# A transformer layer on eight cores: compression blocks read from PSUM, and two products in plain float32

**Trace summary.** The page is one execution under the profiler, slowest core; times in us unless marked ns, Lnnn a source line. Parts: engine busy times, 40 slices in busy tenths (PEclk is TensorE's granted clock), DMA queues, the critical chain, the costliest instruction groups (busy, mean ns, idle before and its releaser), DMA issues.

```text
span 313.7 us, 4397 instructions; the slowest of 8 cores (312.0 to 313.7 us)
## 1 busy us (share of the span) xinstructions
PE 293.2 (93%) x1581; PEld 246.0 (78%) x1581; DVE 260.8 (83%) x380; ACT 223.0 (71%) x340; POOL 61.3 (20%) x63
## 2 busy tenths in 40 slices
PE   7899975999999999999999999987999999999991
PEld 3688844999998887788887786765788888888891
DVE  2478999477986979999997999998999889889486
ACT  3565992195777698989689995925969779779430
POOL 4003297017011410793353000000000000000000
PEclk9999999899999999999999999997999999999997
DMA  7999798022794068403038999999999999999001
GB/s 140 313 326 334 247 294 258 7 67 73 217 330 187 0 181 297 195 0 136 0 134 262 252 361 336 338 337 335 337 345 332 345 341 334 337 338 338 28 2 67
DMA packets 12134, 71.39 MB, mean 228 GB/s; under 512 B 1424, under 2 KB 1696, under 8 KB 4944
## 3 DMA queue, kind: packets, MB, share of 16 engines
q1 hardware_dynamic: 11808, 70.36, 67.8%
q0 software_dynamic: 304, 0.74, 1.0%
HBM read 70.57 MB, written 0.52 MB: 227 GB/s over the span
## 4 chain that ended last, share of the span: by engine, by line
PE 68%; DVE 21%; DMA 5%; issue 2%; ACT 2%; POOL 1%; SPq 0%; DVEq 0%
PE ps L1246 50%; DVE w_lo L941 12%; PE ps L1435 4%; PE ps L1287 4%; PE ps L1422 4%; PE ps L1407 4%; DMA w_raw<-w_q 3%; DMA x_raw<-x_t 2%; DVE pt_lo L1077 1%; PE ps L1616 1%; DVE k_slc L949 1%; DVE kcs L995 1%; DVE kcs L994 1%; ACT k_slc L706 1%; DVE stats L1174 1%
## 5 line engine op out<-in xcount | busy, mean ns | idle before, releaser
L941 DVE TENSOR_TENSOR w_lo<-w_raw,w_hi 128x1024 fp32r<-128x1024 f32 (+3 forms) x130 | 149.3, 1196 | 12.3 <-ACT w_hi L699 11.6
L699 ACT ACTIVATE w_hi<-w_raw 128x1024 fp32r<-128x1024 f32 (+3 forms) x130 | 120.9, 986 | 10.1 <-DMA w_raw<-w_q 3.0
L1246 PE MATMUL ps<-w_hi,turned_hi 128*128 128x512 f32 (+1 forms) x88 | 33.4, 394 | 2.7 <-DVE w_lo L941 2.5
L1246 PE MATMUL ps<-w_lo,turned_hi 128*128 128x512 f32 (+1 forms) x88 | 32.1, 380 | 0.0
L1246 PE MATMUL ps<-w_hi,turned_lo 128*128 128x512 f32 (+1 forms) x88 | 32.0, 378 | 0.0
L1077 DVE TENSOR_TENSOR pt_lo<-ps,pt_hi 128x512 fp32r<-128x512 f32 (+1 forms) x32 | 21.2, 684 | 3.6 <-ACT pt_hi L805 3.4
L1246 PEld LDWEIGHTS ps<-w_hi,turned_hi 128*128 128x128 f32 x88 | 16.6, 192 | 7.0 <-issue 3.0
L1246 PE MATMUL ps<-w_hi,u_hi 128*128 128x256 f32 (+1 forms) x96 | 21.7, 321 | 0.2 <-DVE u_lo L1215 0.2
L1246 PE MATMUL ps<-w_lo,u_hi 128*128 128x256 f32 (+1 forms) x96 | 21.5, 319 | 0.0
L1246 PE MATMUL ps<-w_hi,u_lo 128*128 128x256 f32 (+1 forms) x96 | 21.5, 318 | 0.0
L1246 PE MATMUL ps<-w_hi,xh 128*128 128x256 f32 (+3 forms) x56 | 19.1, 341 | 2.4 <-DVE w_lo L941 2.4
(11 more groups left out here) (200 smaller groups left out, 651.3 us busy)
## 6 DMA issues: line engine op xcount, KB each, us to landing
w_raw<-w_up SPq DMA_DIRECT2D x16, 1024.0 KB, 22.4
w_raw<-w_down SPq DMA_DIRECT2D x16, 1024.0 KB, 23.5
w_raw<-w_gate SPq DMA_DIRECT2D x8, 1024.0 KB, 7.3
w_raw<-w_q SPq DMA_DIRECT2D x4, 1024.0 KB, 8.4
w_raw<-w_cmp_w SPq DMA_DIRECT2D x4, 1024.0 KB, 6.4
w_raw<-w_branch SPq DMA_DIRECT2D x4, 1024.0 KB, 5.7
w_raw<-w_out SPq DMA_DIRECT2D x4, 1024.0 KB, 13.7
x_raw<-x_t SPq DMA_DIRECT2D x7, 512.0 KB, 12.2
```

The source lines that it names most:

```text
L699: act.activation(hi_of(n)[:, tiles], unit(w_raw, RAW_SLOT, n)[:, tiles], ACT.Copy).then_inc(w_hi_ready, 1)
L941: dve.tensor_tensor(lo_of(n)[:, tiles], unit(w_raw, RAW_SLOT, n)[:, tiles], hi_of(n)[:, tiles], ALU.subtract).then_inc(w_lo_ready, 1)
L1246: done = pe.matmul(to, stat, moving[columns], start=first and n == 0, stop=last and n == 2)
```

**Old kernel.**

- time, three runs: 317.73 us median (316.69, 317.73, 327.22)
- profiled execution: 315.61 us, span of its slowest core 313.7 us
- granted TensorE clock, the eight cores: 0.982 to 0.994
- busy: TensorE, VectorE, ScalarE, GpSimd: 293.2, 260.8, 223.0, 61.3 us
- chain that ended last: TensorE 68%, VectorE 21%, DMA 5%
- weight splits, low parts (VectorE): 130, 149.3 us
- weight splits, high parts (ScalarE): 130, 120.9 us
- HBM read: 70.57 MB, 227 GB/s over the span

**Reference program.**

```python
q_a, kc, vc, ks, vs, kw, vw, g_a, q_b, k_b, v_b, gate_a, gate_b = jnp.split(u @ w_in, ...)
idx = jnp.arange(n_c)[:, None] * 16 + jnp.arange(32)[None, :]      # 63 overlapping blocks of 32 tokens
k_cmp = compress_blocks(kc[:, idx], pos_k, w1k, w2k)               # gelu((blocks + pos) @ w1) @ w2
v_cmp = compress_blocks(vc[:, idx], pos_v, w1v, w2v)
o_a = nsa_attention(...)                     # compressed, selected and window branches, gated
o_b = banded_attention(...)                  # window of 128, with sinks
merged = jax.nn.sigmoid(gate_a) * (o_a @ w_branch_a) + jax.nn.sigmoid(gate_b) * (o_b @ w_branch_b)
h = layer_norm(alpha * h + merged @ w_out)
ff = jnp.square(jax.nn.relu(h @ w_up)) @ w_down
h = layer_norm(alpha * h + ff)
```

**Patch.** The copies of the tokens and GpSimd's adds go; VectorE reads the tokens from PSUM, adds the positions and writes block order, even and odd tokens apart. The four output units and the two branch units of the second mixer are no longer split: their products are one float32 matmul each, with the unsplit stationary operand. The order of splits on ScalarE and VectorE moves: the first three up units are split ahead of the norm's statistics on VectorE. The output units are loaded ahead of the residual and the norm rows. Ten float32r filler matmuls ahead of the feed-forward part become three of float32.

```diff
-           + [(186, LATE + 2, LAST, LATE)] + [(at, U["out2"], LAST, U["out0"]) for at in (123, 139)])
+           + [(186, LATE + 2, LAST, LATE)] + [(at, U["up0"], LAST, U["out0"]) for at in (123, 139)])
+WHOLE = [n for n, (name, _, _) in enumerate(UNITS) if name.startswith("out") or name in ("branch2", "branch3")]
+SPLIT = [n for n in range(len(UNITS)) if n not in WHOLE]
...
+    def block_tokens(kind, g, parity):
+
+        rows = wide((KC_BANK, VC_BANK)[kind])[g * HEAD_DIM:(g + 1) * HEAD_DIM, :]
+        return bass.AP(tensor=rows.tensor, offset=rows.offset + parity,
+                       ap=[list(rows.ap[0]), [2, CT], [CMP_STRIDE, CB - 1]])
...
-        for n in range(U["kb"], LATE + 4):
+        for n in range(U["kb"], U["up0"]):
             load_unit(n)
...
-            for g in range(KV):
-                seq = kcs[KV * kind + g][:, :].rearrange("p (c t two) -> p two t c", t=CT // 2, two=2)
-                for late in range(2):
-                    tiles = slice(late * CT // 2, (late + 1) * CT // 2)
-                    pool.tensor_tensor(cx_raw[kind][:, tiles, g * CB:(g + 1) * CB - 1],
...
-        for name in ("kb", "q0", "q1"):
-            split(U[name])
-
-        act.wait_ge(unit_done, U["kb"])
-        for g in range(KV):
-            rows = slice(g * HEAD_DIM, (g + 1) * HEAD_DIM)
-            act.activation(kcs[g][0:HEAD_DIM, :], wide(KC_BANK)[rows, :], ACT.Copy).then_inc(kc_staged, 1)
-            act.activation(kcs[g][HEAD_DIM:P, 0:SEQ - 1], wide(KC_BANK)[rows, 1:SEQ], ACT.Copy).then_inc(kc_staged, 1)
-        for name in ("q2", "q3"):
+        for name in ("kb", "q0", "q1", "q2", "q3"):
             split(U[name])
...
-        split(U["out0"])
-        split(U["out1"])
...
-            act.activation(turned_hi[:, half * HT:(half + 1) * HT, :],
-                           ps[:, MT_BANK + half, :].rearrange("p (t q) -> p t q", t=HT), ACT.Copy).then_inc(mt_hi_ready, 1)
-            split(U[f"out{half + 2}"])
-        for name in ("up0", "up1", "up2"):
+            act.activation(turned[:, half * HT:(half + 1) * HT, :],
+                           ps[:, MT_BANK + half, :].rearrange("p (t q) -> p t q", t=HT), ACT.Copy).then_inc(mt_ready, 1)
+        for name in ("up0", "up1", "up2", "up3"):
             split(U[name])
...
+        def blocks(kind):
+
+            dve.wait_ge(pos_in, 16)
+            dve.wait_ge(edge_ready, kind + 1)
+            for g in range(KV):
+                for parity in range(2):
+                    rows = slice(parity * HEAD_DIM, (parity + 1) * HEAD_DIM)
+                    dve.tensor_tensor(cx_raw[kind][rows, :, g * CB:(g + 1) * CB - 1], block_tokens(kind, g, parity),
+                                      pos_t[rows, kind, :].unsqueeze(2).to_broadcast([HEAD_DIM, CT, CB - 1]),
+                                      ALU.add).then_inc(cx_ready, 1)
...
-        for name in ("q0", "q1"):
+        for name in ("q0", "q1", "q2", "q3"):
             split(U[name])
-
         dve.wait_ge(unit_done, U["kb"])
-        for g in range(KV):
-            rows = slice(g * HEAD_DIM, (g + 1) * HEAD_DIM)
-            dve.tensor_copy(kcs[KV + g][0:HEAD_DIM, :], wide(VC_BANK)[rows, :]).then_inc(vc_staged, 1)
-            dve.tensor_copy(kcs[KV + g][HEAD_DIM:P, 0:SEQ - 1], wide(VC_BANK)[rows, 1:SEQ]).then_inc(vc_staged, 1)
-        for name in ("q2", "q3", "v0"):
-            split(U[name])
+        blocks(0)
+        split(U["v0"])
         keys_low("swa", KB_BANK)
         split(U["v1"])
-        dve.wait_ge(unit_done, U["q3"] + 1)
-        dve.tensor_copy(q_rows[:, 1, :], ps[:, Q_BANK[1], :]).then_inc(q_copied[1], 1)
+        blocks(1)
+        blocks_low(0)
         split(U["cmp_w1_0"])
...
-        merge(0)
-        split_half(U["out0"], 0)
-        merged_low(0)
...
-        for name in ("out3", "up0"):
+        for half in range(2):
+            merge(half)
+        for name in ("up0", "up1", "up2"):
             split(U[name])
...
-        pe.wait_ge(kc_staged, 2 * KV)
+        pe.wait_ge(cx_ready, 2 * KV)
...
-                pe.wait_ge(vc_staged, 2 * KV)
+                pe.wait_ge(cx_ready, 2 * 2 * KV)
...
+            if m == "nsa":
+                if half == 0:
+                    if k % 2 == 0:
+                        pe.wait_ge(o_ready, 2 * (KV + k // 2 + 1))
+                    whole_ready(n)
+                done = pe.matmul(to, o_raw[m][:, k, :], raw_of(n)[:, t, cols], start=k == 0, stop=k == HEADS // 2 - 1)
...
+        def out_product(k, parts):
+
+            n, t = U["out0"] + k // 2, k % 2
+            whole_ready(n)
+            for i in parts:
+                done = pe.matmul(sum_part(i), turned[:, k, :], raw_of(n)[:, t, SUM_PARTS[i]], start=k == 0, stop=k == KT - 1)
+            return done
...
-        for _ in range(10):
-            pe.matmul(ps[:, UP_BANK[1], :], turned_hi[:, 0, :], turned_hi[:, 0:HT, :].rearrange("p t q -> p (t q)"),
+        for _ in range(3):
+            pe.matmul(ps[:, UP_BANK[1], :], turned[:, 0, :], turned[:, 0:HT, :].rearrange("p t q -> p (t q)"),
                       start=True, stop=True)
```

More of the change, by code:

```diff
@@ L104, with ring @@
 HI_RING = ([(43 + 8 * i, 0, LAST, 0) for i in range(3)] + [(169 + 8 * i, 0, U["q3"], 0) for i in range(2)]
-           + [(186, LATE + 2, LAST, LATE)] + [(at, U["out2"], LAST, U["out0"]) for at in (123, 139)])
-def ring(places):
-    slots, before, uses, holder, count = [], [], [], {}, {}
-    for n in range(len(UNITS)):
+           + [(186, LATE + 2, LAST, LATE)] + [(at, U["up0"], LAST, U["out0"]) for at in (123, 139)])
+WHOLE = [n for n, (name, _, _) in enumerate(UNITS) if name.startswith("out") or name in ("branch2", "branch3")]
+SPLIT = [n for n in range(len(UNITS)) if n not in WHOLE]
+def ring(places, members):
+    slots, before, uses, holder, count = {}, {}, {}, {}, {}
+    for n in members:
         usable = [s for s, place in enumerate(places) if place[1] <= n <= place[2]]
         slot = min(usable, key=lambda s: (holder.get(s, -1), s))
-        slots.append(slot)
-        before.append(holder.get(slot))
-        uses.append(count.get(slot, 0))
+        slots[n] = slot
+        before[n] = holder.get(slot)
+        uses[n] = count.get(slot, 0)
         holder[slot] = n
-        count[slot] = uses[-1] + 1
+        count[slot] = uses[n] + 1
     return slots, before, uses
 def low_parts(n, half):
-    return 2 * n + half + 1
-RAW_SLOT, RAW_BEFORE, RAW_USE = ring(RAW_RING)
-HI_SLOT, HI_BEFORE, _ = ring(HI_RING)
+    return 2 * SPLIT.index(n) + half + 1
+RAW_SLOT, RAW_BEFORE, RAW_USE = ring(RAW_RING, range(len(UNITS)))
+HI_SLOT, HI_BEFORE, _ = ring(HI_RING, SPLIT)
 def attention_units():
@@ L162 @@
 SPLIT0 = U["cmp_w1_1"]
-BESIDE = [(n, half) for n in range(SPLIT0, U["out0"]) for half in range(2)]
+BESIDE = [(n, half) for n in SPLIT if SPLIT0 <= n < U["out0"] for half in range(2)]
 CLOSING = {u["block0"] + len(u["blocks"]) - 1: u for u in ATT if u["closes"]}
@@ L182, in attention_order @@
             "out_part": [0.48] * len(STEP_END), "out": [0.7] * len(STEP_END),
-            "o_high": [0.27] * len(STEP_END), "o_low": [0.34] * len(STEP_END),
+            "o_high": [0.27] * KV, "o_low": [0.34] * KV,
             "ks_high": [0.48] * 4 * KV, "ks_low": [0.6] * 4 * KV, "kw_high": [1.3], "kw_low": [1.6],
@@ L189, in attention_order @@
             "split_low": [UNITS[n][1] * UNITS[n][2] / 1800 for n, _ in BESIDE],
-            "branch_b": [0.64] * HEADS, "branch_a": [0.64] * FIRST_A}
+            "branch_b": [0.64] * HEADS, "branch_a": [0.87] * FIRST_A}
     engines = {"pe": ("project_kw", "project_ks", "gelu_turn", "compress", "turn", "weigh", "scores", "piece", "branch_b", "branch_a"),
@@ L253, in needs @@
                                      **split(U["branch0"] + n % (HEADS // 2) // 2, n % 2)},
-                "branch_a": lambda: {"branch_b": HEADS, "o_low": KV + 1, **split(U["branch2"], n)}}[kind]()
+                "branch_a": lambda: {"branch_b": HEADS, "out": KV + 1}}[kind]()
     ends = {kind: [] for kind in work}
@@ L326, in layer @@
     o_raw = {m: sb(f"o_raw_{m}", 123 + 2 * i, [P, HEADS // 2, P]) for i, m in enumerate(MIXERS)}
-    o_lo = {m: sb(f"o_lo_{m}", 123 + 2 * i, [P, HEADS // 2, P], F32R) for i, m in enumerate(MIXERS)}
-    o_hi = {m: sb(f"o_hi_{m}", 127 + 2 * i, [P, HEADS // 2, P], F32R) for i, m in enumerate(MIXERS)}
+    o_lo = sb("o_lo", 123, [P, HEADS // 2, P], F32R)
+    o_hi = sb("o_hi", 127, [P, HEADS // 2, P], F32R)
     o_part = sb("o_part", 144.75, [HEAD_DIM, R, P])
@@ L346, in layer @@
     v_cmp = sb("v_cmp", 185, [CB, KV, 2 * HEAD_DIM], F32R)
-    kcs = [sb(f"kcs{i}", 147 + 4 * i, [P, SEQ]) for i in range(2 * KV)]
     cx_raw = [sb(f"cx_raw{i}", 131 + 8 * i, [P, CT, KV * CB]) for i in range(2)]
@@ L369, in layer @@
     side_b = sb("side_b", 151, [P, D_MODEL])
+    turned = sb("turned", 165, [P, KT, P])
     turned_hi = sb("turned_hi", 165, [P, KT, P], F32R)
@@ L423, in layer @@
     t_cmp_ready = sem("t_cmp_ready")
-    kc_staged = sem("kc_staged")
-    vc_staged = sem("vc_staged")
```

(78 more changed lines are left out.)

**Estimate beforehand.** VectorE was taken to set the pace at the start (net -2.0 us), a busy TensorE at the end (net -0.7 us), everything after bound by TensorE and unchanged. Sum -2.7 us from 317.2: 314.5 us, range 309 to 320.

**After the run.** The kernel now needs 1.1% more time.

The changed kernel is slower by about 1%: 320.37 us median against 316.94 us for the kernel before on the same chip, ratio 1.0109 with a 95% interval of 1.0091 to 1.0127. Some executions of either kernel were disturbed, with one die at a lower clock; the ratio leaves them out. The profiled execution has spans of 310.7 to 319.0 us on the eight cores, where the kernel before had 312.0 to 313.7 us. So not only is the slowest core later: the cores now lie 8.3 us apart.

The account below looks back on a forecast made before the run.

Parts of the forecast that it names:

- the norm's statistics would come 3.2 us later: At the first norm, after the output product: its statistics were to start some 3.2 us later than before.
- the way to the other side: Before the first norm: reordered loads bring third up unit's weights 3 to 5 us later, norm waits, 321 us; over 2% slower 0.07.
- The start: At the kernel's start, VectorE's copies and splits: TensorE gets second value weights 2 to 3.5 us earlier, net -2.0 us.
- Float32 products: At the end, 24 products of 512 columns: 0.88 instead of 0.70 us each, +4.3 us; about 1 us back from vanished waits.
- Behind the norm: After the first norm: second up weights split beforehand, saving TensorE's 2.15 us wait and nine slow matmuls, about 3.9 us returned.

**Why the prediction was wrong.**

**Main cause.** The change moves the loads of the residual and the norm rows (2.5 MB) behind the four output units. Those wait for buffers until 179 us, so DMA was busy only 39% from 164 to 180 us (89% before), and the rows then ran ahead of the feed-forward weights. The splits of the second and third up unit, which the change also moves ahead of the first norm's statistics, had to wait for these weights, the third unit's until 207.1 us on the slowest core. VectorE, in order, could not start the sum until 210.5 us, 5.1 us after the output product had ended. The loss needs both moves. With the loads' order alone put back the kernel took 309.9 us instead of 320.4 us, 2% less than the kernel before (ratio 0.9788, four executions); with the splits alone put back behind the norm it took 315.0 us, and with both put back 314.2 us. So the early splits are a gain where their weights are there, and the loss comes from the loads that make them wait: of the 10.5 us that the loads' order gave back, 6.5 us lie between the output product and the mean and variance and 2.4 us behind, and 1.6 us stood ahead of anything it moves.

**The step that failed.** The forecast added up that the norm's statistics would come 3.2 us later, by the matmuls alone, with the splits ahead of them ready in time: a wait of the statistics for these splits was put at nothing in the sum. It named late loads as the way to the other side, at 321 us, and gave "slower by over 2%" 0.07; the range ended at 320 us. The start of the sum came 5.2 us later in the median of the eight cores and 7.2 us on the slowest (203.3 to 210.5), although the output product ended 1.1 us earlier in the median. The trace of the kernel before gave a warning: on its slowest core the third up unit's weights were split at 202.24 us, right as they landed, and the sum started at 203.3 us, so a split of 2 x 1.2 us had no room in between. That alone did not cost the time, though: with the loads' order put back ScalarE split all three units from 193.98 us on without a wait (slowest core), and the mean and variance came 1.3 us after the end of the output product (1.5 us before, medians). What the sum left out is that the diff moved 2.5 MB ahead of these weights in the same queue; the way that the forecast named beside its sum, 321 us, is the one that came, at 320.4 us.

**The start, forecast -2.0 us: right in the median, less on the slowest core.** The change puts the query splits ahead of the compression tokens, and TensorE was to get the second value weights 2 to 3.5 us earlier. It got them 2.7 us earlier in the median of the eight cores (54.8 to 52.1), but only 1.5 us on the slowest (54.8 to 53.3). It reached the second mixer's branch product 2.3 us earlier in the median (183.4 to 181.1) and 0.9 us on the slowest core; in the three kernels with orders put back, which start alike, 3.2 to 3.9 us in the median. The forecast did not see that the fourth query unit's load, split at 35.9 to 40.1 us, would now set the pace and part the cores. The adds cost 4.9 us for four, the figure forecast, and the second four ran beside a full TensorE.

**Float32 products, forecast +4.3 us with 1 us back: right in price, too high in sum.** Six products took 5.17 us (183.85 to 189.02), 0.86 us each, against 0.69. From the second mixer's first branch product to the end of the output product the stage took 21.6 instead of 20.1 us, on the slowest cores. So +1.5 us: the 24 products cost 4.1 us more (24 x 0.17), and the difference, 2.6 us instead of 1, is what went with the waits for splits and low parts. The Trainium skill, "FP8 and Floating Point Precision", section "TensorE Precision Notes", says that true float32 takes four passes through the array; the trace fits, with 0.86 us for 512 columns where one float32r matmul starts 0.23 us after the other, 3.8 times as much.

**Behind the norm, forecast -3.9 us: right as a mechanism, half of it given back in the outcome.** The second up unit was to be split before the norm, so that TensorE would not wait behind it and fall to the slow clock. From the mean and variance to the end the kernel took 107.3 us before and 105.4 us as changed, -1.9 us. With the loads' order put back it took 103.05 us, -4.3 us; with the splits behind the norm it was 107.3 us again, under either order of loads. In the changed kernel TensorE had idled 6.98 us, and the next ten matmuls ran about 0.43 instead of 0.23 us apart until 221.6 us, at a granted clock of 0.51, the level of 1.2 GHz; that is some 2.0 us (10 x 0.2) of the missing 2.4 us.

The slowest cores add up: -0.9 us at the branch product's start, +1.5 us in the products, +6.6 us from the end of the output product to the mean and variance (1.5 to 8.1 us), -1.9 us behind it, together +5.3 us, the difference of the spans (313.7 to 319.0). The medians of the eight cores' spans differ by 3.4 us (312.8 to 316.2), as much as the medians of all executions.

Left open: the residual and the norm rows were not moved one by one. The third up unit lands at 200.1 us on one core and 207.1 us on another: these two cores are 3.9 us apart already at the branch product (179.9 and 183.9 us), and where the other 3.1 us come from is not known, nor why the fourth query unit's landing differs by 4.2 us.

**What to carry to other kernels.**

An instruction moved forward on an in-order engine is only early if its data are: read the landing time of its load in the trace, and put the slack beside the thing that will stand behind it. Loads issued by one engine go in order too: a load that waits for a buffer holds back all that could have gone, so place loads without a wait where DMA is idle, ahead of those that wait. Two reorderings of one change have to be taken apart together: alone, each of the two put back told another story (-5.4 and -10.5 us), and only the table of four showed that early splits gain 4.3 us once the loads come first.

**What the runs showed of the hardware.**

- The spread of the cores can point at a load. The changed kernel had spans of 310.7 to 319.0 us, against 312.0 to 313.7 us before. Its order of cores is that in which the norm's sum started, from 203.5 us (310.7 us span) to 210.5 us (319.0 us). About half of the spread, 4.3 of 8.3 us, stood already when TensorE got the second value weights (49.1 to 53.4 us), behind the fourth query unit's landing.
- VectorE reads PSUM with strides of 2 and 16 elements, 64x1008 elements into block order, and adds the positions in 1.21 us, no more than the 1.22 us of a flat copy of 64x1024.
- A plain float32 matmul of 512 columns shows as two records of 0.43 us each, at a granted clock of 1.00, and needs no low part from the other engines.
- Loads issued on one queue came one behind the other: up units issued from 182.5 us landed at 201 us and later, behind 2.5 MB of rows. The Trainium skill, "DMA: Bandwidth & Descriptors", section "Two DMAs through the same engine are not ordered", says that descriptors within one queue of one DMA engine start in order; the trace fits: the four up units, issued one behind the other, were split by ScalarE as they landed, at 200.98, 203.84, 207.14 and 210.15 us.
